# One of two modulation rows moved from TensorE to VectorE, at the start of a decoder layer

## The edit

The weights of the two rows are loaded in turn. Row 0 stays on TensorE. Each chunk of row 1 is multiplied on VectorE with the SiLU of c (one scalar for each partition) and added into one tile of 128x1024, and at the end two matmuls with a matrix of ones sum that tile over the partitions. A tile of x is scaled and transposed after each chunk of row 0.

```diff
             for n in range(2 * DC):
+                i, k = n % 2, n // 2
                 if n >= NW:
-                    sp.wait_ge(chunk_used, n - NW + 1)
-                sp.dma_start(wbuf[:, n % NW], w_ada[n // DC, n % DC]).then_inc(w_ld[n % NW], 16)
+                    sp.wait_ge((row_mm, sliced)[i], k - NW // 2 + 1)
+                sp.dma_start(wbuf[:, n % NW], w_ada[i, k]).then_inc(w_ld[n % NW], 16)
...
-            for n in range(2 * DC):
-                i, k = n // DC, n % DC
+            for k in range(DC):
+                n = 2 * k
                 pe.wait_ge(w_ld[n % NW], 16 * (n // NW + 1))
-                if i == 1 and k == 0:
-
-                    pe.wait_ge(mod_done, 1)
                 for half in range(2):
                     mm = pe.matmul(ps_m[:, half], c_wide[:, k], wbuf[:, n % NW, half * HALF:half * HALF + HALF],
                                    start=(k == 0), stop=(k == DC - 1))
-                mm.then_inc(chunk_used, 1)
-                if n % 2:
...
-                if n == 11:
-                    columns(0)
+                mm.then_inc(row_mm, 1)
+                pe.wait_ge(scaled, k + 1)
+                if k >= 2:
+                    pe.wait_ge(x_copied, k - 1)
+                for c in range(DC):
+                    mm = pe.transpose(ps_x[:, k % 2, c], xs[:, k, c * P:c * P + P], ident[:])
+                mm.then_inc(x_turned, 1)
+            pe.wait_ge(ready, 1)
+            pe.wait_ge(sliced, DC)
+            pe.wait_ge(mod_done, 1)
+            for half in range(2):
+                mm = pe.matmul(ps_m[:, half], ones[:], modb[1][:, half * HALF:half * HALF + HALF], start=True, stop=True)
+            mm.then_inc(sum_mm, 1)
+            columns(0)
             columns(1)
...
+            def slice_row(k):
+                n = 2 * k + 1
+                chunk = wbuf[:, n % NW]
+                dve.wait_ge(w_ld[n % NW], 16 * (n // NW + 1))
+                if k == 0:
+                    nc.vector.tensor_scalar(modb[1][:], chunk, c_silu[:, 0:1], None, ALU.mult).then_inc(sliced, 1)
+                else:
+                    dve.wait_ge(sliced, k)
+                    nc.vector.scalar_tensor_tensor(out=modb[1][:], in0=chunk, scalar=c_silu[:, k:k + 1], in1=modb[1][:],
+                                                   op0=ALU.mult, op1=ALU.add).then_inc(sliced, 1)
...
+            for k in range(DC):
+                slice_row(k)
+                scale_rows(k)
+            dve.wait_ge(row_mm, DC)
+            dve.wait_ge(b_in, 16)
+            biased(0)
+            dve.wait_ge(sum_mm, 1)
+            biased(1)
+            dve.wait_ge(cols_mm, 1)
+            nc.vector.tensor_copy(mod_cols[:, 1], ps_c[:, :, 0]).then_inc(cols_done, 1)
```

More of the change, by code:

```diff
@@ L1033, in modulate_and_norm @@
         ready, silu_done, wide_done, ident_done = sem("ready"), sem("silu"), sem("wide"), sem("ident")
-        chunk_used, mod_mm, mod_done, cols_mm, cols_done = map(sem, "chunk_used mod_mm mod_done cols_mm cols_done".split())
+        row_mm, sliced, sum_mm, mod_done, cols_mm, cols_done = map(sem, "row_mm sliced sum_mm mod_done cols_mm cols_done".split())
         sq_done, rt_done, inv_done, scaled, x_turned, x_copied = map(sem, "sq rt inv scaled turned copied".split())
@@ L1130, in scale_rows, with biased @@
                 nc.vector.tensor_scalar(xs[:, t], xs[:, t], inv[:, t:t + 1], None, ALU.mult).then_inc(scaled, 1)
[L1132 to L1139, removed]
-                nc.vector.tensor_tensor(modb[i][:], ps_m[:].rearrange("p a b -> p (a b)"), bias[:, i], ALU.add).then_inc(mod_done, 1)
+            def slice_row(k):
[8 more added lines that the diff above has]
+                                                   op0=ALU.mult, op1=ALU.add).then_inc(sliced, 1)
+            def biased(i):
+                nc.vector.tensor_tensor(modb[i][:], ps_m[:].rearrange("p a b -> p (a b)"), bias[:, i], ALU.add).then_inc(mod_done, 1)
+            for k in range(DC):
[8 more added lines that the diff above has]
+            nc.vector.tensor_copy(mod_cols[:, 1], ps_c[:, :, 0]).then_inc(cols_done, 1)
             dve.wait_ge(cols_mm, 2)
```

## What the kernel has to compute

```python
mod = (jax.nn.silu(c) @ w_ada[l] + b_ada[l]).reshape(B, N_ADA, D)      # D = 1024, N_ADA = 6
shift1, scale1, gate1, shift2, scale2, gate2 = [mod[:, i, None, :] for i in range(N_ADA)]
h = rms_norm(x, norm_g[l, 0]) * (1.0 + scale1) + shift1                # x: 1024 tokens x 1024
z = h @ w_in[l]
...
```

## The kernel as it stood

| what | value |
|---|---|
| time, median of 3 runs (lowest, highest) | 2797.76 us (2791.83, 2802.93) |
| the profiled execution: time, span | 2799.45 us, 2797.7 us |
| mean granted TensorE clock | 0.979 |
| busy share PE, PEld, DVE, ACT, POOL | 95%, 84%, 83%, 45%, 39% |
| mean DMA rate | 284 GB/s |

### Profiler output for the unedited kernel

The page is one execution under the profiler, slowest core; times in us unless marked ns, Lnnn a source line. Parts: engine busy times, 40 slices in busy tenths (PEclk is TensorE's granted clock), DMA queues, the critical chain, the costliest instruction groups (busy, mean ns, idle before and its releaser), DMA issues.

```text
span 2797.7 us, 42430 instructions
## 1 busy us (share of the span) xinstructions
PE 2650.5 (95%) x15119; PEld 2343.4 (84%) x15119; DVE 2317.3 (83%) x4254; ACT 1260.6 (45%) x2432; POOL 1103.8 (39%) x779
## 2 busy tenths in 40 slices
PE   7999787889988999999999999988999999999998
PEld 4887655668878999999999999987888788788887
DVE  3462486448889999999999876759999999999998
ACT  4211485222222398999999982222222222222223
POOL 0000000001114344444445665645666766666662
PEclk9999998999999999999999999999999999999999
DMA  6641002223437789999999999989999999999997
GB/s 227 236 160 41 10 1 83 77 80 127 141 115 276 278 293 321 325 321 326 315 325 323 400 399 399 378 322 369 401 406 395 405 406 404 391 403 406 401 403 268
DMA packets 326103, 794.40 MB, mean 284 GB/s; under 512 B 28832, under 2 KB 127808, under 8 KB 324416
## 3 DMA queue, kind: packets, MB, share of 16 engines
q0 software_dynamic: 110592, 402.70, 38.3%
q1 hardware_dynamic: 195776, 343.68, 34.7%
q10 hardware_dynamic: 19584, 46.15, 4.2%
HBM read 694.11 MB, written 98.30 MB: 283 GB/s over the span
## 4 chain that ended last, share of the span: by engine, by line
PE 43%; DVE 17%; DMA 8%; issue 7%; ACT 1%; POOL 1%; SPq 0%; DVEq 0%; ACTq 0%
PE ps_up L418 36%; DVE row_sum L120 11%; DMA stage<-v_cols 6%; PE ps_g L465 5%; PE ps_y L829 2%; DVE acc L883 1%; DMA stage<-expert_act 1%; DVE coef_lo L904 1%; POOL fetched L97 1%; ACT v_hi L796 1%; PE ps_g L433 1%; DVE fetched L115 0%; DVE topi L525 0%; DVE col_lo L510 0%; DMA fetched<-v_cols,row_index 0%
## 5 line engine op out<-in xcount | busy, mean ns | idle before, releaser
L97 POOL DMA_INDIRECT fetched<-u_rows,row_index x384 | 554.3, 1443 | 692.1 <-DVE row_act L115 572.9
L97 POOL DMA_INDIRECT fetched<-v_cols,row_index x384 | 545.3, 1420 | 350.4 <-DVE row_sum L120 294.3
L418 PE MATMUL ps_up<-h_hi,col_hi 128*128 128x320 f32 (+1 forms) x2288 | 552.7, 322 | 22.3 <-DVE col_lo L510 13.8
L418 PE MATMUL ps_up<-h_hi,col_lo 128*128 128x320 f32 (+1 forms) x2288 | 544.6, 318 | 5.6 <-issue 5.6
L418 PE MATMUL ps_up<-h_lo,col_hi 128*128 128x320 f32 (+1 forms) x2288 | 545.1, 318 | 0.0
L120 DVE SCALAR_TENSOR_TENSOR row_sum<-fetched,row_act,row_sum 128x1024 f32<-128x1024 f32 x381 | 486.1, 1276 | 1.4 <-DMA fetched<-v_cols,row_index 0.2
L115 DVE CUSTOM_DVE_ANT_0 fetched<-fetched,h_rows_then_gates 128x1024 f32<-128x1024 f32 x384 | 452.5, 1221 | 25.7 <-DMA fetched<-u_rows,row_index 14.8
L829 PE MATMUL ps_y<-v_hi,coef_hi 128*128 128x512 f32 x1280 | 398.7, 393 | 32.9 <-DVE coef_lo L904 30.1
L796 ACT ACTIVATE v_hi<-stage 128x1024 fp32r<-128x1024 f32 x128 | 136.0, 1063 | 635.8 <-DMA stage<-v_cols 632.3
L418 PEld LDWEIGHTS ps_up<-h_hi,col_hi 128*128 128x128 f32 x2288 | 385.6, 189 | 39.3 <-issue 29.2
L418 PEld LDWEIGHTS ps_up<-h_lo,col_hi 128*128 128x128 f32 x2288 | 388.6, 188 | 10.7
(11 more groups left out here) (244 smaller groups left out, 3465.5 us busy)
## 6 DMA issues: line engine op xcount, KB each, us to landing
stage<-cols SPq DMA_DIRECT2D x144, 512.0 KB
stage<-v_cols SPq DMA_DIRECT2D x128, 512.0 KB
expert_act<-stage ACTq DMA_DIRECT2D x128, 320.0 KB
stage<-expert_act SPq DMA_DIRECT2D x128, 320.0 KB
z_t<-w_ada SPq DMA_DIRECT2D x48, 512.0 KB, 6.1
expert_gate<-g_buf SPq DMA_DIRECT2D x40, 512.0 KB
g_raw<-expert_gate SPq DMA_DIRECT2D x64, 320.0 KB
h_rows_then_gates<-expert_gate SPq DMA_DIRECT2D x64, 320.0 KB
```

The costliest lines, as they stand in the source:

```text
L97: nc.gpsimd.indirect_dma_start(self.buf[:, n % NBUF], None, rows, bass.IndirectOffsetOnAxis(ap=self.at[:, tile, k:k + 1], axis=0)).then_in ...
L418: mm = pe.matmul(ps_up[:, b, half, 0:width], w[:, b, k], h[:, k, a:a + width], start=(k == 0 and i == 0), stop=(k == DC - 1 and i == 2))
```

## Forecast, written ahead of the run

TensorE's passes bound the first stage before, the loads after: last chunk at 40 us plus 8.5 us behind it ends the stage near 48.5 instead of 53.6 us. These 5 us pass on: 2793 us, 8 times in 10 between 2785 and 2800.

## Timing with the edit

New time over old: 0.9967, so close to no change.

The changed kernel takes 2790.77 us (median of 12 runs, 2786.72 to 2794.03) beside 2798.18 us before (12 runs, 2791.83 to 2802.93). The ratio is 0.9967, with a 95% interval of 0.9958 to 0.9975. The medians differ by 7.4 us; by the ratio the change saves 9.2 us, between 7.0 and 11.8 us (share times 2800 us). That is faster by less than half a per cent.

What follows compares the result with a forecast made beforehand.

Steps and rivals of the forecast that it cites:

- TensorE bounds the first stage before the change: First stage before the change: TensorE's 64 passes for the two rows take 32 us and set the pace, not the transfers.
- VectorE takes the row at 1.285 us a chunk: First stage after the change: eight VectorE operations of 1.285 us, 10 us in all, mostly in its idle time.
- The loads bind what is left: First stage after the change: 13.6 MB at 424 GB/s load until about 34 us; with waiting reloads, last chunk at 40 us.
- the tail behind it: Behind the last chunk: last slice, scaling, bias add, sum with ones, second add, transposes and column, with hand-overs 8.5 us.
- The stage ends 5 us earlier: End of the first stage: near 48.5 us instead of 53.6 us, and these 5 us should pass to the kernel's end.
- the sum: First stage after the change: last chunk at 40 us and 8.5 us behind it, ending near 48.5 us.
- that sum's end: Whole kernel: the 5 us saved in the first stage, 0.2% of the kernel, are the effect at the end.
- The strongest way to slower: TensorE at half clock through the first-stage loop plus serial tail: stage some 4 us later, 2802 us; over 0.5% slower: 0.03.

## Review

### Why the prediction was right, and what it left out

The main cause of the gain is twofold. The first projection starts 4.9 us earlier, at 55.9 instead of 60.8 us, because row 1 of the modulation left TensorE. And TensorE's program became 28 passes shorter (32 of row 1 less 4 with ones), which takes most or all of a stop of 5.6 us away, right behind a loop some 800 us into the kernel: with 28 idle transposes added to the changed kernel, the stop was back with 5.06 us and the kernel took 0.9992 of the time before, where the changed kernel takes 0.9967. In the profiled executions the stretch with the stop is 6.9 us shorter (164.6 instead of 171.5 us); the spans differ by 10.2 us, as the rest gives 1.6 us back.

- *TensorE bounds the first stage before the change, the transfers don't.* Right. With 14 wide matmuls of row 1 (28 passes) cut to 7 narrow ones and all loads kept, the scale column was ready at 46.5 us instead of 53.6 us.
- *VectorE takes the row at 1.285 us a chunk, mostly in idle time.* Right: 1.284 us.
- *The loads bind what is left, the last chunk comes at 40 us, and the tail behind it takes 8.5 us.* The mechanism was right, the first size a little off: the last slice starts at 41.9 us and the column is done 8.1 us later, at 50.0 instead of the expected 48.5 us. The 1.0 MB of bias in the queue is what held the chunks up: with it sent last, the last slice started at 38.7 us. The order of the loads was not needed: with row 1 still on VectorE but loaded behind row 0, the column was ready at 49.5 us and the kernel took 2791.5 us.
- *The stage ends 5 us earlier, and that passes to the end, as nothing in the projection can start earlier.* The stage ended 3.6 us earlier; the sum left out that ScalarE is also free earlier, which takes away a wait of 1.15 us for the split weights, so the start is 4.9 us earlier after all. That a later start passes on one for one is shown within 3 or 4 us: a delay of 17.45 us in the changed kernel at this place cost 17.6 us by the ratios. But it is not all that passes.
- *The failed step is that sum's end: 5 us, 0.2% of the kernel, as the whole effect.* It counted the removed matmuls as time in their own stage alone. Measured were 7.4 us between the medians and 9.2 us by the ratio. The stretch from the last matmul of the loop that ends near 800 us to the first gate matmul, which the change does not touch, takes 170.9 to 171.5 us in the three profiled executions with TensorE's old program length (the kernel before, the same delayed by 16 additions on VectorE, and the changed kernel with 28 transposes) and 164.6 to 167.8 us in the five of the changed program without them: 4.7 us between the means. The time came within the range because that range was wide enough for it.
- *The strongest way to slower, TensorE at half clock through the whole loop.* It happened in part. The granted clock is 0.66 from 20 to 30 us, and four passes span 2.62 us there; from 30 to 50 us it is 1.00. TensorE was waiting for VectorE at that time (5.79 us ahead of the transposes at 25.56 us), which had waited 6.77 us for a chunk, so it seems to have cost little; no run varied it.

How long the stop is differs between the executions of the changed program (0 to 2.9 us), and each kernel has one profiled execution. The split into 4.9 and about 4.7 us is therefore an estimate, good to some us, as other stretches of single executions also differ, by up to 4 us together.

### What to carry to other kernels

Work taken from an engine that binds a short stage is worth no more than the distance to the next limit, here the loads; find that limit, and the engine that becomes free beside it, before adding up the busy time. Where a program has loops and is long, compare the stretches that a change does not touch as well: here TensorE's program, 28 passes shorter, moved a stop of some us to a later place, or took it away, and about half of a small gain came from that. A delay put in at the border of the stage, and idle instructions that restore the program's length, told the two apart.

### What the runs showed of the hardware that was not expected

TensorE stops behind a loop's end without a wait on any engine or transfer of the kernel's own. The transfers of the kernel before from 812.5 to 818 us, by queue (packets, MB, share of 16 engines):

```profile
q1 hardware_dynamic: 946, 0.91, 47.5%
q0 software_dynamic: 170, 0.61, 30.4%
q8 instruction: 1, 0.02, 1.0%
```

One packet of the instruction queue falls into the stop, among full traffic of the kernel's own. From 596 to 815 us, through the whole loop, that queue (q8) brought nothing; the one packet starts at 815.3 us, 5.1 us after TensorE's first matmul behind the loop, and TensorE goes on 2.3 us after that. So it is in all eight executions with a stop, counted from the first matmul behind the loop: the packet starts at 4.4 to 6.3 us, and TensorE goes on 2.3 to 2.5 us after it started, at 6.7 to 8.6 us, wherever it had stopped. It stopped at 1.9 us for 5.6, 5.1 and 5.1 us (the kernel before, the same with 16 additions, the changed kernel with 28 transposes), at 3.9 us for 3.1 us (the kernel before with 14 passes of row 1 fewer), and at 5.7 us for 1.0, 1.0, 1.6 and 2.9 us (four variants of the changed kernel). In the changed kernel's own execution the packet comes early. Its transfers from 805.5 to 806 us hold it:

```profile
q8 instruction: 1, 0.02, 12.3%
```

That is 2.2 us after the first matmul behind the loop (803.62 us), before TensorE reaches the place at 5.7 us where the variants stop, and it doesn't stop. So it looks like a piece of TensorE's program that comes only behind the loop; the engine stops if it reaches the piece's border before that, and a shorter program ahead puts the border later: 11 passes behind the loop with the old length, 25 with 14 passes fewer, 37 with 28 fewer. The border's dependence on the length is shown by the run with 28 transposes, which put it back to 11 passes. That the stop is the arrival of program code is read from the times of this packet and the missing wait; why the packet came earlier in the changed kernel's execution stays open.

The Trainium skill, page "Runtime: NRT & Kernel Launch", section "Instruction fetch mechanics", says that a sequencer fetches its program in blocks of 16 KiB through its own DMA queue while it executes, and that a taken branch to code outside the two blocks it holds makes it wait for a fetch. The trace agrees with the blocks and the queue: one instruction packet of 0.02 MB, and a stop until shortly after it. The wait at a taken branch is not quite this case: the stop lies 11 to 37 passes behind the end of the loop.
